# Contiguous weight blocks for the prompt's last stages, and cache pages with two keys to a partition

## The chip, the cores and the metric

The kernel runs on one core of a Trainium2 chip. The metric is device time in microseconds (us) of one execution. Engines are TensorE (PE in the profile, PEld for its weight loads), VectorE (DVE), ScalarE (ACT), GpSimd (POOL) and SyncE (SP). The core's 16 DMA engines move data between device memory and the on-chip memory of 128 partitions. DMAs are issued from SP (queue q1), from ScalarE (q10) and, for gathers by index, from POOL (q0).

## The reference, cut to what matters

One layer of a decoder in float32, for a prompt of 1,024 tokens and 8 sequences of 4 new tokens. Three attention branches are gated and merged, then a product-key expert layer ("peer") follows, then a norm.

```
merged = sigmoid(g0) * (o_mla @ w_o_mla) + sigmoid(g1) * (o_dil @ w_o_dil) + sigmoid(g2) * (o_mem @ w_o_mem)
h = x + merged @ w_out              # the gates g0, g1, g2 are xn @ the last 3,072 columns of w_in
q = rmsnorm(h) @ w_peer_q           # scores against sub keys, top 16, 128 experts a token
h = h + sum_k gelu(x . u[e_k]) * gate_k * v[e_k]
```

For the new tokens the first branch reads a paged cache: 64 pages a sequence, chosen by a page table, each of 128 keys of 288 numbers (256 latent, 32 rotary). Scores against all 8,192 past keys go through one softmax, and the weighted sum of the latents is the result. No past key is masked.

## The kernel before, in words

The first part (to about 1,330 us) computes projections and the prompt's attention and leaves its results in device memory. From there on everything lives in `peer_experts` (line 2274). Its main work is a pipeline of turns: a tile of 128 tokens has 32 turns, and in each turn POOL issues four gathers of 128 rows of U (L2415) and four of V (L2434), each row 4,096 bytes to one partition. VectorE multiplies the U rows with the tokens (L2533, the "dots"), TensorE sums the V rows (L2655). There are two slots for U and two for V.

Beside it run four side streams, each with a part for SP, ScalarE, VectorE and TensorE: `prompt_tail_streams`, `sample_latent_streams`, `sample_window_streams` and `sample_tail_streams`. All streams yield the time, in turns, at which their next step is due, and `in_time` merges them, while the program is built, into one order of instructions for each engine. On the chip an engine works through that order; what waits holds up all that stands behind it.

`prompt_tail_streams` (line 1980) has two passes of 512 tokens. Each has 24 gate products (8 blocks of 128 columns by 3 branches: L2105 for the gate, L2108 for the branch's output weights), then the product with w_out (L2133), then queries (L2159) and scores (L2170). The gate weights `wg` and branch weights `wo` of a step are loaded by SP (L2053, L2054) into a ring of three slots, the query weights `wq` (L2083) into another ring of three; scores are stored at L2035. In the first pass the queries of its first tile of 128 tokens come ahead of those of its other three, so that experts can be chosen early; the first pass ends before the gathers begin, the second runs beside them. A load of gate weights picks 128 of w_in's columns, so a partition receives 8 runs of 512 bytes; so do the query weights, and the branch weights with 4 or 2 runs.

`sample_latent_streams` (line 1119) goes through the paged cache in 64 chunks. A chunk is 4 sequences by 2 pages. SP loads the pages of two of its sequences and ScalarE those of the other two (`load_pages`, L1163 to L1177), into `kv`, a ring of four chunks, after a wait for the chunk that used the slot before (`attended`). A page of 128 keys by 1,152 bytes goes one key to a partition: `kv[u][:, bb, g, :]` is all 128 partitions, sequence `bb`, page `g` of the pair. TensorE turns the tiles (L1234, L1237), ScalarE and VectorE copy them (L1349, L1422), then come scores (L1249, L1252), the softmax and the weighted sum (L1262, L1270).

```
kv = [sb(f"kv{u}", [P, RB, PG, ROW]) for u in range(KB)]
wg = [part(u * D, D).rearrange("p (k n) -> p k n", k=KD) for u in range(RW)]
wo = [part(3 * D + u * TB, TB).rearrange("p (k n) -> p k n", k=4) for u in range(RW)]
wq = [late[:, u * D:(u + 1) * D].rearrange("p (k n) -> p k n", k=KD) for u in range(3)]
```

Of the kernel before, what the change touches and what calls it, by code (L numbers as in the profile page):

```python
# [15 lines left out]
ds = bass.ds  # L16

P = 128
D = 1024
# [10 lines left out]
KD = D // P  # L30
# [14 lines left out]
C_GATE = C_MEM + HM * EM  # L45
PROJ = C_GATE
HP, NK, QH, TOPK = 8, 128, 128, 16
# [1071 lines left out]
def sample_latent_streams(nc, a, r, table, sb, banks, sems, start, per, before):  # L1119
# [4 lines left out]

    PG, RB = 2, 4
    W = PG * P
    NC = N_PAGES // PG
    ROUNDS = DB // RB
    CHUNKS = ROUNDS * NC
    QR = H_MLA * DT  # L1130
# [8 lines left out]
    kv = [sb(f"kv{u}", [P, RB, PG, ROW]) for u in range(KB)]  # L1139
    krot = sb("krot", [P, PG, RB, ROPE])  # L1140
    kT_all, kp = sb("kT", [P, RB, 2, W]), sb("kp", [P, W])
    kT = [kT_all[:, bb, :, :] for bb in range(RB)]

    w = kv[KB - 1].rearrange("p b g c -> p (b g c)")[:, 0:2 * H_MLA * P].rearrange("p (k h c) -> p k h c", k=2, h=H_MLA)
    wukT = kT_all[0:NOPE].rearrange("p b k c -> p (b k c)").rearrange("p (h c) -> p h c", h=H_MLA)
    nm, nb, al = sb("nm", [P, 1]), [sb(f"nb{u}", [P, 1]) for u in range(2)], sb("al", [P, 1])
    lc, l = sb("lc", [P, 1]), sb("l", [P, 1])
    p, pT = sb("p", [P, W]), sb("pT", [P, PG, P])
    lat, latT = sb("lat", [P, KV_LORA]), sb("latT", [P, 2, H_MLA, RB * DT])
# [6 lines left out]
    kv_loaded = sems(" ".join(f"kv_loaded{u}" for u in range(KB)), 0)  # L1156
    turned, copied = (s.turned0, s.turned1), (s.copied0, s.copied1)
    N_LOADED = 16 * (9 + DB)

    ST = NC + 1  # L1160
    begin = lambda q: start + per * q + (q // NC) * 2 * per

# [5 lines left out]
    def load_pages(eng, q, seqs):  # L1168
        rd, n, u = q // NC, q % NC, q % KB
        pages = [(bb, g, eng.value_load(table[0:1, (rd * RB + bb) * N_PAGES + n * PG + g:(rd * RB + bb) * N_PAGES + n * PG + g + 1],  # L1170
                                        min_val=0, max_val=POOL_PAGES - 1)) for bb in seqs for g in range(PG)]
        if q >= KB:
            eng.wait_ge(s.attended, (q - KB) // NC * ST + (q - KB) % NC + 1)
        elif q == KB - 1:
            eng.wait_ge(s.w_turned, 4)
        for bb, g, page in pages:
            eng.dma_start(kv[u][:, bb, g, :], a.cache_mla[ds(page, 1), :, :].squeeze(0)).then_inc(kv_loaded[u], 16)  # L1177

    def sync(sp):
        yield start - 6 * per  # L1180
# [25 lines left out]
    def tensor(pe):  # L1206
# [33 lines left out]
        def scores(q):  # L1240
            rd = q // NC
            done = (q + 1) * UNITS
            pe.wait_ge(copied[0], (done + 1) // 2)
            pe.wait_ge(copied[1], done // 2)
            if q == 0:
                pe.wait_ge(s.q_ready, 2 + DB)
            if q:
                pe.wait_ge(s.probs_ready, rd * ST + q % NC)
            pe.matmul(psc[:, 0:W], qrot[rd][:, :, :, :].rearrange("p b h t -> p (b h t)"), kp[:, :], start=True, stop=False)  # L1249
            for k in range(2):  # L1250
                for bb in range(RB):
                    mm = pe.matmul(psc[bb * QR:(bb + 1) * QR, 0:W], qlat[:, k, rd * RB + bb, :, :].rearrange("p h t -> p (h t)"),  # L1252
                                   kT[bb][:, k, :], start=False, stop=(k == 1))
            mm.then_inc(s.scores_ready, 1)
# [80 lines left out]
    def scalar(act):  # L1335
        def copies():
            for q in range(CHUNKS):
                for i in range(UNITS):
# [9 lines left out]
                    dst = kp[:, :] if i == 0 else kT[(i - 1) // 2][:, (i - 1) % 2, :]  # L1348
                    act.copy(dst, bank[b][:, 0:W]).then_inc(copied[b], 1)  # L1349

        def exponents():
            for rd in range(ROUNDS):
                for n in range(ST):
# [9 lines left out]
                    if n < NC:  # L1363
                        act.activation(p, psc[:, 0:W], ACT.Exp, bias=nb[1 - n % 2][:, :], scale=MLA_SCALE,
                                       accum_out=lc[:, :]).then_inc(s.probs_ready, 1)
# [614 lines left out]
def prompt_tail_streams(nc, a, r, sb, banks, sems, starts, per):  # L1980
# [4 lines left out]
    TB = SEQ // 2  # L1985
    NB = TB // P
    N = KD * 3
    RW = 3
# [7 lines left out]
    part = lambda at, n: second[:, at:at + n]  # L1996
    wg = [part(u * D, D).rearrange("p (k n) -> p k n", k=KD) for u in range(RW)]
    wo = [part(3 * D + u * TB, TB).rearrange("p (k n) -> p k n", k=4) for u in range(RW)]
# [4 lines left out]
    late = first[:, 0:2 * KD, :].rearrange("p k n -> p (k n)")  # L2003
    wq = [late[:, u * D:(u + 1) * D].rearrange("p (k n) -> p k n", k=KD) for u in range(3)]
# [8 lines left out]
    w_loaded = sems(" ".join(f"w_loaded{u}" for u in range(RW)), 0)  # L2013
    wq_loaded = sems(" ".join(f"wq_loaded{u}" for u in range(3)), 0)
    x_loaded = sems("x_loaded0 x_loaded1", 0)
    gates = a.w_in[:, C_GATE:].rearrange("(k p) (b n) -> p k b n", p=P, b=3)
    branches = ((a.w_o_mla, 0, 4), (a.w_o_dil, 4, 2), (a.w_o_mem, 6, 4))
    wqv = a.w_peer_q.rearrange("(k p) n -> p k n", p=P)

    items = [(0, c, 0, 1, starts[1] + per * 0.5 * c) for c in range(2 * HP)]  # L2020
    items += [(0, c, 1, NB, starts[2] + per * 0.9 * c) for c in range(2 * HP)]
# [9 lines left out]
    def store(sp, i):  # L2031
        z, c, t0, t1, _ = items[i]
        sp.wait_ge(s.scores_copied, i + 1)
        rows = a.scores[z * TB + t0 * P:z * TB + t1 * P, c, :]
        sp.dma_start(rows.rearrange("(t p) n -> p t n", p=P), sc[i % 2][:, 0:t1 - t0, :]).then_inc(scores_stored[i % 2], 16)  # L2035

    def sync(sp):
        for z in range(PASSES):
            yield start_of(z) - 3 * per
            if z:  # L2040
                for sem in scores_stored:
                    sp.wait_ge(sem, 8 * 2 * FIRST)
                sp.wait_ge(s.h_stored, 16 * NB)
                sp.wait_ge(s.xn_stored, 16 * NB)
            sp.dma_start(xT, a.xT_h[z]).then_inc(s.loaded, 16)
            sp.dma_start(oT, a.oT_h[z]).then_inc(s.loaded, 16)
            for m in range(N):
                c, b, M = m // 3, m % 3, z * N + m
                yield g_at(z, m) - 2.5 * per
                if M >= RW:  # L2050
                    sp.wait_ge(s.product_ready, M - RW + 1)
                w, _, kk = branches[b]
                sp.dma_start(wg[M % RW], gates[:, :, b, c * P:(c + 1) * P]).then_inc(w_loaded[M % RW], 16)  # L2053
                sp.dma_start(wo[M % RW][:, 0:kk, :], w.rearrange("(k p) n -> p k n", p=P)[:, :, c * P:(c + 1) * P]).then_inc(w_loaded[M % RW], 16)  # L2054
            yield g_at(z, N - 1) + 1.3 * per
            sp.wait_ge(s.product_ready, (z + 1) * N)
            for c in range(2):
                sp.dma_start(wo_out[:, c, :, :], a.w_out.rearrange("(k p) n -> p k n", p=P)[:, :, c * TB:(c + 1) * TB]).then_inc(s.wout_loaded, 16)
            sp.dma_start(gain, a.g_ffn.partition_broadcast(P)).then_inc(s.gain_loaded, 16)
            for t in range(2):  # L2060
                sp.dma_start(h[t], a.x[rows_of(z, t), :]).then_inc(x_loaded[t], 16)
            for t in range(NB):
                T_ = z * NB + t
                yield o_at(z, t) + 2.2 * per
                sp.wait_ge(s.h_ready, 2 * T_ + 2)
                sp.dma_start(a.h[rows_of(z, t), :], h[t % 2]).then_inc(s.h_stored, 16)
                sp.wait_ge(s.xn_ready, T_ + 1)
                sp.dma_start(a.xn2[rows_of(z, t), :], xn).then_inc(s.xn_stored, 16)
                if t + 2 < NB:
                    sp.wait_ge(s.h_stored, 16 * T_ + 16)  # L2070
                    sp.dma_start(h[t % 2], a.x[rows_of(z, t + 2), :]).then_inc(x_loaded[t % 2], 16)
            yield o_at(z, NB - 1) + 2.25 * per
            sp.wait_ge(s.out_ready, (z + 1) * 2 * NB)
            sp.dma_start(keys, a.peer_sub_keys.rearrange("c n e -> n c e")).then_inc(s.keys_loaded, 16)
            free = o_at(z, NB - 1) + 2.25 * per
            mine = of_pass(z)
            for group in [mine[n:n + 2 * HP] for n in range(0, len(mine), 2 * HP)]:
                for i in group:
                    c = items[i][1]
                    yield max(items[i][4] - 1.9 * step(i) * per, free)  # L2080
                    if i - mine[0] >= 3:
                        sp.wait_ge(s.q_ready, i - 2)
                    sp.dma_start(wq[i % 3], wqv[:, :, c * QH:(c + 1) * QH]).then_inc(wq_loaded[i % 3], 16)  # L2083
                    if i - group[0] >= 4:
                        store(sp, i - 4)
                free = items[group[-1]][4] + 1.5 * step(group[-1]) * per
                yield free
                for i in group[-4:]:
                    store(sp, i)
# [614 lines left out]
def build(nc, i, outs):  # L2704
# [4 lines left out]
    a = Dram()  # L2709
# [15 lines left out]
    a.w_o_mem = i["w_o_mem"]  # L2725
    a.w_out = i["w_out"]
    a.g_ffn = i["g_ffn"]
    a.w_peer_q = i["w_peer_q"]
    a.peer_sub_keys = i["peer_sub_keys"]
    a.peer_u = i["peer_u"]  # L2730
# [33 lines left out]
    with ExitStack() as whole, nc.semaphore("old_rows_stored") as old_rows_stored, nc.semaphore("new_rows_stored") as new_rows_stored, \  # L2764
# [16 lines left out]
        with ExitStack() as ctx:  # L2781
            own = lambda n, shape: ctx.enter_context(nc.sbuf_tensor(n, shape, F32))
            xT = own("xT", [P, KD, T])
            with ExitStack() as early:
                w_in = [early.enter_context(nc.sbuf_tensor(f"w_in{u}", [P, KD, PROJ // 8], F32)) for u in range(2)]
# [94 lines left out]
    }  # L2880

# [27 lines left out]
```

## Time and profile before

| what | value |
|---|---|
| median of 3 runs | 5,270.25 us (5,268.97 to 5,271.53) |
| the profiled execution | 5,276.93 us |
| its span, first to last instruction | 5,275.3 us |
| busy: PE / DVE / POOL / ACT | 3,295.0 / 2,496.8 / 2,106.5 / 582.4 us |
| moved by the DMA engines | 1,544.92 MB in 666,319 packets |
| of it gathers and other POOL DMAs (q0) | 1,110.68 MB |
| SP's queue (q1) / ScalarE's queue (q10) | 329.21 MB / 102.27 MB |

Engines overlap, so busy times add up to more than the span. Rows of the page with 40 digits or numbers cut the span, or the window asked for, in 40 equal slices. "DMA" rows give the busy share of the DMA engines in tenths (9 is 90% or more), GB/s what they moved. A queue's share is the time that its packets took, as a share of 16 engines over the window; time in which a packet is held up counts as busy. A packet is one contiguous run; besides those with data there are small ones that report completion.

### The profile page before, as it was taken

The numbers are of one execution on the slowest core, as the hardware profiler recorded it, in microseconds if no ns is written. First come the engines' busy times: TensorE is split into PE (matmuls) and PEld (weight loads), VectorE is DVE, ScalarE is ACT, GpSimd is POOL, SyncE is SP. The second block draws the span as 40 slices with busy tenths as digits, with TensorE's granted clock in tenths as the row PEclk, the third lists the DMA queues.
The fourth block names the chain that finished last, engine by engine and source line by source line (L and its number), as shares of the span: only waits on it lengthen the run. The fifth ranks groups of instructions, "written<-read, shape, count | busy, mean of one in ns | idle before, by whom it ended". The sixth has DMA issues, their size and how long they took to land.

```text
span 5275.3 us, 51934 instructions
## 1 busy us (share of the span) xinstructions
PE 3295.0 (62%) x16372; PEld 1574.0 (30%) x16372; DVE 2496.8 (47%) x5985; ACT 582.4 (11%) x1547; POOL 2106.5 (40%) x2221
## 2 busy tenths in 40 slices
PE   6699646797798798667366665666432363433335
PEld 3355335575345443223122222222100141100000
DVE  2011334545111587554566666565675653556520
ACT  1000122322001001000011211211100010000000
POOL 0000100100000145665655555555565554677766
PEclk8899877998898899888578787777655656655667
DMA  5912533202424599999999999999899999999999
GB/s 195 315 58 73 194 115 111 69 24 57 128 68 160 196 338 335 405 410 387 380 386 367 382 377 365 378 377 375 314 411 377 408 410 417 407 401 409 398 372 365
DMA packets 666319, 1544.92 MB, mean 293 GB/s; under 512 B 71737, under 2 KB 351769, under 8 KB 663690
## 3 DMA queue, kind: packets, MB, share of 16 engines
q0 software_dynamic: 305664, 1110.68, 53.9%
q1 hardware_dynamic: 305466, 329.21, 18.9%
q10 hardware_dynamic: 54960, 102.27, 5.7%
q8 instruction: 109, 1.79, 0.1%
q14 instruction: 120, 0.98, 0.1%
HBM read 1472.92 MB, written 117.67 MB: 302 GB/s over the span
## 4 chain that ended last, share of the span: by engine, by line
PE 20%; DMA 18%; DVE 16%; POOL 10%; issue 6%; SPq 3%; ACT 1%; ACTq 0%; DVEq 0%; POOLq 0%
DVE peer_ub L2533 11%; DMA peer_ub<-in_peer_u,peer_eid 10%; PE peer_acc L2655 6%; POOL peer_ub L2415 5%; POOL peer_vb L2434 4%; PE peer_bank L2105 3%; DMA peer_vb<-in_peer_v,peer_eidT 3%; PE peer_bank L2159 3%; PE peer_bank L1237 2%; PE peer_bank L2133 2%; SPq L1545 1%; DMA peer_arena<-in_w_peer_q 1%; PE peer_ptu L1270 1%; DMA peer_arena<-in_cache_dil 1%; DMA peer_arena<-in_w_out 1%
## 5 line engine op out<-in xcount | busy, mean ns | idle before, releaser
L2415 POOL DMA_INDIRECT peer_ub<-in_peer_u,peer_eid x1024 | 993.1, 970 | 1406.4 <-DVE peer_act_in L2533 665.2
L2533 DVE CUSTOM_DVE_ANT_0 peer_ub<-peer_ub,peer_xp 128x1024 f32<-128x1024 f32 x1056 | 1225.7, 1217 | 628.7 <-DMA peer_ub<-in_peer_u,peer_eid 586.4
L2655 PE MATMUL peer_acc<-peer_vb,peer_Z 128*32 128x512 f32 x4000 | 782.3, 924 | 915.6 <-DMA peer_vb<-in_peer_v,peer_eidT 911.1
L2434 POOL DMA_INDIRECT peer_vb<-in_peer_v,peer_eidT x1000 | 969.3, 969 | 429.7 <-issue 278.2
L2655 PEld LDWEIGHTS peer_acc<-peer_vb,peer_Z 128*32 128x32 f32 x4000 | 141.8, 147 | 1390.1 <-DMA peer_vb<-in_peer_v,peer_eidT 1032.8
L268 PE MATMUL proj_acc<-w_in,xT 128*128 128x436 f32 x1152 | 426.7, 533 | 45.0 <-DMA w_in<-in_w_in 41.7
L2105 PE MATMUL peer_bank<-peer_arena 128*128 128x512 f32 x768 | 353.2, 614 | 76.5 <-issue 29.5
L1237 PE MATMUL peer_bank<-ident,peer_arena 128*128 128x128 f32 x1024 | 215.4, 318 | 213.2 <-DVE peer_arena L1422 164.2
L268 PEld LDWEIGHTS proj_acc<-w_in,xT 128*128 128x128 f32 x1152 | 220.2, 192 | 251.3 <-issue 246.2
L488 POOL TENSOR_TENSOR lat_ytmp<-lat_y,lat_ytab 128x192 f32<-128x192 f32 x36 | 21.3, 592 | 642.5 <-DMA lat_ytab<-in_rope_dil 640.4
L2159 PE MATMUL peer_bank<-peer_arena 128*128 128x128 f32 (+2 forms) x768 | 245.8, 476 | 17.9 <-DMA peer_arena<-in_w_peer_q 17.9
L287 DVE COPY proj_o<-proj_acc 128x436 f32<-128x436 f32 x72 | 44.1, 612 | 428.5 <-PE proj_acc L268 428.5
L1349 ACT COPY peer_arena<-peer_bank 128x256 f32<-128x256 f32 x384 | 134.4, 374 | 904.1 <-PE peer_bank L1234 505.4
L2105 PEld LDWEIGHTS peer_bank<-peer_arena 128*128 128x128 f32 x768 | 150.6, 198 | 271.7 <-issue 271.6
L1237 PEld LDWEIGHTS peer_bank<-ident,peer_arena 128*128 128x128 f32 x1024 | 123.4, 156 | 340.5 <-DVE peer_arena L1422 174.4
L1422 DVE COPY peer_arena<-peer_bank 128x256 f32<-128x256 f32 x192 | 81.2, 423 | 290.2 <-PE peer_bank L1237 289.9
L2159 PEld LDWEIGHTS peer_bank<-peer_arena 128*128 128x128 f32 x768 | 132.1, 202 | 124.8 <-issue 73.2
L2438 POOL MEMSET peer_Z<- 128x4096 f32 x1 | 3.5, 3512 | 329.6 <-POOLq L2816 329.6
L2133 PE MATMUL peer_bank<-peer_arena 128*128 128x512 f32 x256 | 118.6, 621 | 21.0 <-DMA peer_arena<-in_w_out 21.0
L1249 PE MATMUL peer_psc<-peer_arena 128*128 128x256 f32 x128 | 56.6, 532 | 94.7 <-DVE peer_arena L1422 48.5
L2558 DVE TENSOR_TENSOR peer_h<-peer_acc,peer_h 128x512 f32<-128x512 f32 x18 | 11.6, 685 | 194.6 <-PE peer_acc L2655 194.6
L1252 PE MATMUL peer_psc<-peer_arena 128*32 128x256 f32 x1024 | 87.5, 470 | 0.0
(407 smaller groups left out, 3970.2 us busy)
## 6 DMA issues: line engine op xcount, KB each, us to landing
peer_arena<-in_w_in SPq DMA_DIRECT2D x72, 512.0 KB, 5.2
peer_arena<-in_cache_mla ACTq DMA_DIRECT2D x256, 144.0 KB
peer_arena<-in_cache_mla SPq DMA_DIRECT2D x256, 144.0 KB
peer_arena<-in_w_peer_q SPq DMA_DIRECT2D x64, 512.0 KB, 6.3
out<-in_cache_dil ACTq DMA_DIRECT2D x8, 4088.0 KB, 87.7
peer_arena<-in_cache_dil SPq DMA_DIRECT2D x144, 128.0 KB, 16.6
peer_ub<-in_peer_u,peer_eid POOLq DMA_INDIRECT x1024
peer_vb<-in_peer_v,peer_eidT POOLq DMA_INDIRECT x1000
```

What stands on the lines that cost most here:

```text
L268: mm = pe.matmul(acc[n % 2][:, 0:chunk], xT[:, k, t * P:(t + 1) * P], wt[u][:, k, :], start=(k == 0), stop=(k == KD - 1))
L1237: mm = pe.transpose(bank[b][:, at], kv[q % KB][:, bb, g, k * P:(k + 1) * P], r.ident)
L1252: mm = pe.matmul(psc[bb * QR:(bb + 1) * QR, 0:W], qlat[:, k, rd * RB + bb, :, :].rearrange("p h t -> p (h t)"), kT[bb][:, k, :], start=Fal ...
L1349: act.copy(dst, bank[b][:, 0:W]).then_inc(copied[b], 1)
L1422: dve.tensor_copy(kT[(i - 1) // 2][:, (i - 1) % 2, :], bank[b][:, 0:W]).then_inc(copied[b], 1)
L2105: mm = pe.matmul(pg[M % 2][:, :], wg[M % RW][:, k, :], xT[:, k, :], start=(k == 0), stop=(k == KD - 1))
L2133: mm = pe.matmul(pg[c][:, :], mT[:, k, t * P:(t + 1) * P], wo_out[:, c, k, :], start=(k == 0), stop=(k == KD - 1))
L2159: mm = pe.matmul(pg[i % 2][:, 0:(t1 - t0) * P], wq[i % 3][:, k, :], x2T[:, k, t0 * P:t1 * P], start=(k == 0), stop=(k == KD - 1))
L2415: pool.indirect_dma_start(ub[n % RING_U][e][:, :], None, a.peer_u, bass.IndirectOffsetOnAxis(ap=at, axis=0)).then_inc(u_loaded[n % RING_U] ...
L2434: pool.indirect_dma_start(rows[e][:, :], None, a.peer_v, bass.IndirectOffsetOnAxis(ap=eidT[t % 2][:, token:token + 1], axis=0)).then_inc(l ...
L2533: ins = dve.tensor_tensor_reduce(out=ub[n % RING_U][e][:, :], in0=ub[n % RING_U][e][:, :], in1=xp[:, :], scale=1.0, scalar=0.0, op0=ALU.mu ...
L2655: mm = pe.matmul(acc[c][e * NS:(e + 1) * NS, :], Z[:, e, j, :], rows[e][:, c * 512:(c + 1) * 512], start=(j == 0), stop=(j == V_TURNS(t) - 1))
```

## The change

Five new inputs are laid out on the host before the launch: for each block of 128 columns of the gates, of the three branches' output weights and of the query weights, one block in which each partition's numbers lie one after the other. The loads at L2053, L2054 and L2083 read these blocks, into the same places and in the same order inside them. A page of the cache is loaded into 64 partitions: keys 2p and 2p+1 of page `g` go to partition 64g+p, as one run of 2,304 bytes. The first of the pair of pages fills the lower 64 partitions and the second the upper 64. The third index of `kv` then tells the even from the odd keys, and the tiles that TensorE turns hold the 256 keys of the two pages in another order. Loads, waits, rings and due times stay as they are; so do the copies of these weights that the new tokens' own stage (L1836) loads from the old arrays.

```diff
@@ sample_latent_streams
     PG, RB = 2, 4
     W = PG * P
+    HALF = P // PG
...
         for bb, g, page in pages:
-            eng.dma_start(kv[u][:, bb, g, :], a.cache_mla[ds(page, 1), :, :].squeeze(0)).then_inc(kv_loaded[u], 16)
+            eng.dma_start(kv[u][g * HALF:(g + 1) * HALF, bb, :, :], a.cache_mla[ds(page, 1), :, :].squeeze(0).rearrange("(p j) c -> p j c", j=PG)).then_inc(kv_loaded[u], 16)
@@ prompt_tail_streams
-    gates = a.w_in[:, C_GATE:].rearrange("(k p) (b n) -> p k b n", p=P, b=3)
-    branches = ((a.w_o_mla, 0, 4), (a.w_o_dil, 4, 2), (a.w_o_mem, 6, 4))
-    wqv = a.w_peer_q.rearrange("(k p) n -> p k n", p=P)
+    branches = ((a.o_mla_blocks, 0, 4), (a.o_dil_blocks, 4, 2), (a.o_mem_blocks, 6, 4))
...
-                w, _, kk = branches[b]
-                sp.dma_start(wg[M % RW], gates[:, :, b, c * P:(c + 1) * P]).then_inc(w_loaded[M % RW], 16)
-                sp.dma_start(wo[M % RW][:, 0:kk, :], w.rearrange("(k p) n -> p k n", p=P)[:, :, c * P:(c + 1) * P]).then_inc(w_loaded[M % RW], 16)
+                blocks, _, kk = branches[b]
+                sp.dma_start(part(M % RW * D, D), a.gate_blocks[c, b]).then_inc(w_loaded[M % RW], 16)
+                sp.dma_start(part(3 * D + M % RW * TB, kk * P), blocks[c]).then_inc(w_loaded[M % RW], 16)
...
-                    sp.dma_start(wq[i % 3], wqv[:, :, c * QH:(c + 1) * QH]).then_inc(wq_loaded[i % 3], 16)
+                    sp.dma_start(late[:, i % 3 * D:(i % 3 + 1) * D], a.query_blocks[c]).then_inc(wq_loaded[i % 3], 16)
@@ the host, before the launch
+def column_blocks(w, n):
+    rows, cols = w.shape
+    return w.reshape(rows // P, P, cols // n, n).transpose(2, 1, 0, 3).reshape(cols // n, P, rows // P * n)
...
+        "gate_blocks": column_blocks(layer["w_in"][:, C_GATE:], P).reshape(3, KD, P, D).transpose(1, 0, 2, 3),
+        **{f"o_{n}_blocks": column_blocks(layer[f"w_o_{n}"], P) for n in ("mla", "dil", "mem")},
+        "query_blocks": column_blocks(layer["w_peer_q"], QH),
```

## Rows read from the trace of the kernel before

**Rows 1.** The page: the DMA engines in 40 slices of the span.

```profile
DMA  5912533202424599999999999999899999999999
```

**Rows 2.** 4,700 to 5,000 us: DMA in 40 slices, queue q0, longest waits.

```profile
GB/s 410 410 410 410 410 409 409 410 409 409 410 409 409 410 411 409 409 409 410 409 409 409 409 410 411 410 409 409 410 374 358 409 329 365 413 410 410 410 410 408
...
q0 software_dynamic: 33280, 121.18, 102.0%
...
PE peer_acc L2655 <- DMA peer_vb<-in_peer_v,peer_eidT: 204.1, 30, 9.1
...
DVE peer_ub L2533 <- DMA peer_ub<-in_peer_u,peer_eid: 120.8, 27, 7.8
```

**Rows 3.** 2,600 to 3,700 us: DMA queues, the chain's shares, waits for gathers.

```profile
DMA packets 165332, 414.20 MB, mean 377 GB/s; under 512 B 18364, under 2 KB 82759, under 8 KB 164986
...
q0 software_dynamic: 91640, 333.70, 79.0%
q1 hardware_dynamic: 37387, 42.36, 11.0%
q10 hardware_dynamic: 36215, 37.10, 10.0%
...
by line: DVE peer_ub L2533 25.9%; PE peer_acc L2655 19.6%; issue 9.3%; PE peer_bank L1237 8.8%; PE peer_ptu L1270 4.5%; PE peer_psc L1252 3.3%; PE peer_psc L1249 2.4%; DMA peer_vb<-in_peer_v,peer_eidT 2.1%; DVE peer_arena L1422 2.0%; ACT pe
...
PE peer_acc L2655 <- DMA peer_vb<-in_peer_v,peer_eidT: 19.4, 3, 10.0
DVE peer_ub L2533 <- DMA peer_ub<-in_peer_u,peer_eid: 15.7, 2, 10.3
```

**Rows 4.** ScalarE's issues of page loads: duration ns min/median/max, first and last start.

```profile
L1177 ACTq DMA_DIRECT2D peer_arena<-in_cache_mla x256: 339/356/1220, 2591.1 to 3696.1; - x128
```

**Rows 5.** Loads into 32 partitions; engines by stretch, the last columns DMA share, GB/s.

```profile
L2370 SPq DMA_DIRECT2D peer_x<-xn_scratch x4: 302/414/426, 4670.0 to 4671.2; - x4
...
4624.00:4628.00 4.00, 0.32 (x4) 0.00 (x0) 0.57 (x1) 0.00 (x0) 2.81 (x3) 0.92 1.03 291
...
4664.00:4672.00 8.00, 3.91 (x18) 0.68 (x10) 4.61 (x21) 3.45 (x5) 6.16 (x7) 0.50 1.03 410
4673.40:4678.60 5.20, 3.64 (x16) 0.68 (x16) 3.32 (x7) 1.49 (x2) 1.36 (x3) 0.50 1.04 285
...
4220.50:4226.00 5.50, 4.33 (x24) 4.04 (x21) 3.26 (x5) 1.08 (x2) 2.56 (x3) 0.63 1.02 417
```

**Rows 6.** Waits for w_peer_q (us, times); chain and timeline in pass one; DMA issues.

```profile
  PE peer_bank L2159: 17.9, 9
...
1667.45 5.78 DMA peer_arena<-in_w_peer_q
...
1718.18 7.00 PE L2159 MATMUL peer_bank<-peer_arena 128*128 128x384 f32 x13 [4.84 <-DMA peer_arena<-in_w_peer_q]
...
nx_x<-in_x SPq DMA_DIRECT2D x9, 512.0 KB, 3.6
```

**Rows 7.** 1,850 to 2,090 us: DMA queues q0 and q1, the chain's shares.

```profile
q0 software_dynamic: 16958, 61.76, 70.4%
q1 hardware_dynamic: 33213, 18.02, 25.6%
...
by line: DMA peer_ub<-in_peer_u,peer_eid 39.4%; DVE peer_ub L2533 30.8%; POOL peer_ub L2415 17.4%; issue 7.9%; DVE peer_jx L2454 1.3%; DVE peer_S L2489 1.0%; DVE peer_num L2490 1.0%; DVE peer_S L2487 0.9%; DVE peer_arena L2220 0.5%; DVE pee
```

**Rows 8.** 2,345 to 2,480 us: DMA in 40 slices, queue q1, the chain.

```profile
GB/s 407 413 404 415 404 414 409 410 408 403 410 408 410 411 412 390 369 410 416 420 410 409 401 301 183 232 402 382 357 410 412 408 410 408 406 417 415 411 408 409
DMA packets 28010, 53.11 MB, mean 393 GB/s; under 512 B 1694, under 2 KB 17113, under 8 KB 27876
...
q1 hardware_dynamic: 15895, 8.94, 21.5%
...
2386.27 10.17 SPq L2035
2396.49 30.12 DMA peer_arena<-in_w_peer_q
```

More of the change, by code:

```diff
@@ L2727, in build @@
     a.g_ffn = i["g_ffn"]
+    a.gate_blocks = i["gate_blocks"]
+    a.o_mla_blocks = i["o_mla_blocks"]
+    a.o_dil_blocks = i["o_dil_blocks"]
+    a.o_mem_blocks = i["o_mem_blocks"]
+    a.query_blocks = i["query_blocks"]
     a.w_peer_q = i["w_peer_q"]
```

## The prediction, made before the change was run

> **What bounds the kernel now.** I read the page's head first [rows 1]: from about 1,850 us on the DMA engines are marked 9 in nearly every slice, while TensorE, the busiest engine of the table, is busy for 62% of the span. Up to there the change touches only one stretch of prompt work, from 1,338 us. A full DMA row does not yet say that transfers set the pace, so I asked each stage which wait ends last. At the end, with gathers alone [rows 2], 121.18 MB in 300 us is the ceiling: about 410 GB/s in most slices, 102.0% of 16 engines. VectorE waited 120.8 us for rows of U there and TensorE 204.1 us for rows of V. In the stage of the paged cache, 2,600 to 3,700 us [rows 3], the same gathers were waited for 15.7 and 19.4 us only, out of 1,100, and the chain is dots, sums and transposes: this stage is paced by its compute streams, with the DMA close behind. Its slack: 333.70 MB of gathers at 410 GB/s are 814 us, queues q1 and q10 took 11.0% and 10.0% of 1,100 us, 231 us; 1,045 us in all, so **55 us** (5%) of the stage are not needed by the DMA.
>
> **Part 1, pages.** 512 pages of 147,456 B are 75.5 MB. The number of DMAs, and the 356 ns that one takes to issue [rows 4], stay, so issuing costs nothing new. TensorE, ScalarE and VectorE get the same tiles with the 256 keys of a chunk in another order; a softmax over all of them doesn't mind. Two things change on the DMA engines.
>
> The packets: 1,152 B to a row of a page become 2,304 B. Queue q10 carried pages alone: 10.0% of 16 x 1,100 us for 37.10 MB is 54.7 ns for one page row with its share of completion writes [rows 3]. A gathered row of 4,096 B took 102.0% of 16 x 300 us over 29,585 rows, 165.5 ns [rows 2]. On the line between them 2,304 B take 98 ns. 65,536 x 54.7 / 16 = 224 us become 32,768 x 98 / 16 = 201 us: **23 us less** of transfer time.
>
> The width: a page now fills 64 partitions, not 128. No load of before does that beside gathers; the nearest are two loads into 32 partitions near the end, L2356 and L2370 [rows 5]. Just before the second of them the engines moved 410 GB/s; in the 4 us of the first 291, in the 5.2 us of the other four (which fill one quarter after the other) 285, with the DMA still marked busy. The same tile loaded into 128 partitions at 4,220 us ran at 417. So a narrow load drags what moves beside it too. The Trainium skill has this rule on the page "SBUF — State Buffer", section "Door 1: The DMA port swizzle": transfer speed depends on how many of the 16 ports the partitions reach, and 64 partitions reach no more than 32 do. By that rule the 32-partition rows are the right neighbours, and the trace agrees, with 291 and 285 against 410 GB/s.
>
> My value takes 288 GB/s while pages are in flight. If the three busy queues take turns, each pair of 2,304 B packets goes with one gathered row, so a chunk of 8 pages (1.18 MB) brings 1.05 MB of gathers with it: 2.23 MB, 5.4 us at 410 and 7.7 us at 288, 2.3 us more, x 64 chunks = **147 us**. The demand rises by 147 - 23 = 124 us; 55 us of it fill the slack, and **+69 us** remain. Ends: below, no loss; the 23 us then shorten transfers that hardly anybody waits for, at most 10 us gained. Above, the loss per narrow byte: (410 - 285) GB/s x 5.2 us is 1.6 us of transfer for 0.52 MB, so 75.5 MB lose 229 us, and 229 - 23 - 55 = +151 us. Page loads run up to four chunks ahead, so their own lateness costs nothing; what is late is gathers, and behind them the dots and sums that stand in order with the attention's work.
>
> **Part 2, weights in the first pass.** Gate products are bound by TensorE there: the weight loads hide behind them, and if they were late the products would be. Queries wait: L2159 waited 17.9 us for w_peer_q, 9 times, over both passes [rows 6], and the chain holds a load of 5.78 us from issue to landing. A contiguous load of the same 512 KB took 3.6 us (nx_x), 2.2 us less. One wait of 4.84 us stands before the second group of the first pass; that one loses 2 us at most, and of the other 13 us, spread over both passes, a few belong here. I take **-4 us**; ends 0 and -10.
>
> **Part 3, weights in the second pass**, beside gathers. From 1,850 to 2,090 us q1 took 25.6% of 240 us, 61 us, for 33,213 packets [rows 7]. As blocks: 3,072 rows of 4,096 B at 165.5 ns, 2,048 of 2,048 B at 88 and 1,024 of 1,024 B at 50 (same line) are 46 us, 15 us less. But the chain is the loop of one U turn, gather, DMA (39.4%), dots, POOL; and a gathered row that took turns with a 512 B packet now takes turns with one eight times as long. Before, each of 942 gathered rows per engine could be held by one 29.6 ns packet, 28 us in all; now by up to 46 us. Ends -15 and +18; I take **-3 us**. From 2,345 to 2,480 us [rows 8] the stage moved 393 GB/s, against the ceiling; 16 query loads go from 1,024 packets at 29.2 ns to 128 at 165.5 ns, 30 to 21 us of transfer, -9 us. The dip to 301, 183 and 232 GB/s comes when TensorE sits in a 30.12 us wait for w_peer_q and the gathers behind it stop: three slices of 3.4 us that lost 4 us. SP's own issues of 10 us (L2035) are the backlog of 512 B packets, which goes as well. I take **-15 us**; ends -25 and 0.
>
> **The sum.** 69 - 4 - 3 - 15 = +47 us on the profiled 5,276.93 us is 5,324; that execution stands 6.7 us above the median of 5,270.25, so the prediction is **5,317 us**.
>
> **Rivals.** *Faster: narrow pages cost nothing or little.* The 32-partition loads were few and read few rows, so their slowness may come from the source, or pages on two queues may spread over the two halves by themselves, since each queue alternates between them. If at most the slack and the saving are eaten (a loss below 78 us), the pages' part is 0 and -22 us remain: 5,248 us. For it: the stage waits for compute, not for gathers [rows 3]. Against: quarters that alternated in the same way still ran at 285 [rows 5]. The Trainium skill, "Perfetto Trace Analysis", section "DMA Optimizations", says that transfers under 2 KB carry large overhead and that bigger ones can improve throughput much. By that rule this rival wins; the trace shows the overhead at 54.7 ns for 1,152 B against 98 worked out for 2,304, which is only 23 us. Chance 0.30.
> *Cancelling:* a loss near 100 us, two thirds of mine, gives 100 - 23 - 55 = +22 us, which the weights take back: 5,270 us, 0.12.
> *Slower still:* the loss goes by bytes, +151 - 22 = +129: 5,399 us; that is in the slower side's 0.58, with some 0.08. So is the case that the pages' pairs of rows are not joined into one packet, which takes the 23 us back: 5,340 us.
> My forecast has the other 0.50 of that side. It decides against the faster rival at a loss of 78 us on 64 chunks, 1.2 us each.
>
> **How the numbers follow.** A measurement of this kernel tells 0.2%, 10.5 us, from no change. The forecast and the slower cases give slower 0.58; the cancelling case 0.12 for within; the faster rival 0.30. The range must take in that rival's 5,248 and the forecast up to a loss of about 220 us: 5,242 to 5,390. The likeliest case's own range is 5,285 to 5,390.
>
> **What would show it.** Right: in the paged stage DMA packets of q1 and q10 halve, GB/s falls below 377, the stage takes longer than before, and the waits of L2533 and L2655 for gathers rise from 15.7 and 19.4 us to far more. Wrong: those waits stay, and the stage keeps its 1,100 us. For the weights: L2159's 17.9 us fall, the dip at 2,425 us and the long SP issues go, and the stage from 1,850 us keeps its length within 15 us. If that stage grows, the taking of turns was underrated; if the second pass shrinks by much more than 18 us, the packets' price was.

## The result and the profile after

The changed kernel took **5,393.91 us** (median of 4 runs, 5,390.91 to 5,398.31), the kernel before 5,270.89 us on the same chip: a ratio of **1.0227, interval 1.0212 to 1.0241**. It is slower, as the forecast had it, but by 123 us where the forecast said 47, and 4 us above the top of the range. The profiled execution stands at 5,390.91 us with a span of 5,389.3 us.

The page of the changed kernel: the DMA engines and what they moved in 40 slices (135 us each), and from its list of groups that of the query products (busy us, mean ns, then the idle time before them and what ended it).

```profile
DMA  5812624103224799999999999999899999999999
GB/s 202 297 56 71 228 76 125 54 23 117 80 95 161 259 321 347 413 413 404 342 332 341 340 346 343 335 338 332 304 406 378 409 412 414 412 397 409 399 375 360
...
L2159 PE MATMUL peer_bank<-peer_arena 128*128 128x128 f32 (+2 forms) x768 | 238.6, 466 | 7.4 <-DMA peer_arena<-in_query_blocks 7.4
```

The marks of the DMA row look as before [rows 1]; the row under it tells the difference. From the 20th slice to the 28th, 2,560 to 3,770 us, the engines are marked 9 and move 332 to 346 GB/s. That plateau is the paged stage. L2159's 17.9 us of waiting for query weights [rows 6] are 7.4 us.

The paged stage of the changed kernel, 2,600 to 3,750 us, first the DMA queues (packets, MB, share of 16 engines):

```profile
DMA packets 124840, 389.51 MB, mean 339 GB/s; under 512 B 17179, under 2 KB 17179, under 8 KB 124499
...
q0 software_dynamic: 86462, 314.84, 78.0%
q1 hardware_dynamic: 19730, 39.48, 12.8%
q10 hardware_dynamic: 18563, 34.22, 12.1%
```

The chain's shares in the same stretch:

```profile
by line: DMA peer_vb<-in_peer_v,peer_eidT 32.0%; DMA peer_ub<-in_peer_u,peer_eid 14.1%; DVE peer_ub L2533 11.9%; PE peer_acc L2655 10.4%; issue 7.2%; POOL peer_ub L2415 4.2%; POOL peer_vb L2434 3.6%; PE peer_bank L1239 2.9%; PE peer_ptu L12
```

And the waits for gathers (us, times, longest):

```profile
PE peer_acc L2655 <- DMA peer_vb<-in_peer_v,peer_eidT: 65.7, 26, 10.9
DVE peer_ub L2533 <- DMA peer_ub<-in_peer_u,peer_eid: 64.3, 24, 22.3
```

Against [rows 3]: gathers and pages together move at 339 instead of 377 GB/s, with the queues' shares at 102.9% instead of 100.0%. So the engines are busy for longer with the same bytes. The chain, of dots, sums and transposes before, is gathers for 46%, and VectorE and TensorE wait 64.3 and 65.7 us for them, where it was 15.7 and 19.4. The packets halved as foreseen, and each got slower: 34.22 MB are 14,853 page packets of 2,304 B, and 12.1% of 16 x 1,150 us over them is **150 ns** (98 forecast); a gathered row took 78.0% of 16 x 1,150 us over 76,865 rows, 187 ns (171 before, from [rows 3]).

The traces also keep every packet by itself, and these records tell which gathers lost. Through the whole paged stage, a gathered row that moved while a page packet was in flight on some engine took 231 ns in the mean in the changed kernel (24,771 rows), one with no page packet in flight 166 ns (58,316 rows). Before, both took 169 to 170 ns. Page packets were in flight for 634 us of the changed kernel's stage, and meanwhile the engines moved 281 GB/s; in the rest of it they moved 398. Before, it was 379 and 374.

How long the stage is can be read from the page loads' own rows: issue durations (ns, least, median, most) and the first and last start.

```profile
L1179 ACTq DMA_DIRECT2D peer_arena<-in_cache_mla x256: 475/491/1602, 2578.4 to 3808.8; - x128
L1179 SPq DMA_DIRECT2D peer_arena<-in_cache_mla x256: 468/469/1357, 2578.5 to 3808.5; - x128
```

From the first to the last load 1,230.4 us went by, against 1,105.0 us [rows 4]: **+125.4 us**, all of the loss and a little more. By the medians, 123 us apart, everything else together is 2 us shorter; the two profiled spans lie 114.0 us apart, so between these two executions it is 11 us shorter. The issue of one load takes longer too, 491 ns on ScalarE against 356.

The second pass's queries in the changed kernel, 2,345 to 2,480 us (DMA in 40 slices, q1):

```profile
GB/s 415 411 418 415 416 407 420 417 411 415 411 416 410 416 416 411 412 420 415 408 415 420 411 409 416 420 403 417 418 416 407 428 410 415 412 410 418 414 410 410
DMA packets 20205, 55.88 MB, mean 414 GB/s; under 512 B 1775, under 2 KB 7407, under 8 KB 20071
...
q1 hardware_dynamic: 7528, 9.67, 19.4%
```

And its stores of scores at L2035 (issue ns: least, median, most):

```profile
L2035 SPq DMA_DIRECT2D scores_scratch<-peer_arena x48: 319/374/437, 1671.8 to 2514.9; - x48
```

The dip to 183 GB/s [rows 8] is gone, and with it SP's 10 us issues: the longest store now takes 437 ns to issue.

### The profile page after: what moved, and what is told of

It is laid out like the page before. It is cut to its first block, busy times and chain, and to the rows that moved or that the text cites. A ratio compares the mean times of both kernels' runs of the same rounds, so it can differ in the third digit from the quotient of the medians.

```text
span 5389.3 us, 51934 instructions
## 1 busy us (share of the span) xinstructions
PE 3324.2 (62%) x16372; PEld 1577.6 (29%) x16372; DVE 2497.6 (46%) x5985; ACT 582.8 (11%) x1547; POOL 2108.9 (39%) x2221
## 4 chain that ended last, share of the span: by engine, by line
DMA 28%; PE 16%; POOL 12%; DVE 11%; issue 6%; SPq 2%; ACT 0%; ACTq 0%; DVEq 0%; POOLq 0%
DMA peer_ub<-in_peer_u,peer_eid 14%; DMA peer_vb<-in_peer_v,peer_eidT 11%; DVE peer_ub L2533 8%; POOL peer_ub L2415 6%; POOL peer_vb L2434 4%; PE peer_acc L2655 4%; PE peer_bank L2105 3%; PE peer_bank L2159 2%; PE peer_bank L2133 2%; SPq L1547 1%; POOL peer_ub L2434 1%; DMA peer_arena<-in_cache_dil 1%; DMA peer_arena<-in_w_out 1%; PE peer_bank L1239 1%; PE peer_ptu L2108 1%
## 5 line engine op out<-in xcount | busy, mean ns | idle before, releaser
L2655 PE MATMUL peer_acc<-peer_vb,peer_Z 128*32 128x512 f32 x4000 | 807.7, 951 | 972.9 <-DMA peer_vb<-in_peer_v,peer_eidT 968.5
L2159 PE MATMUL peer_bank<-peer_arena 128*128 128x128 f32 (+2 forms) x768 | 238.6, 466 | 7.4 <-DMA peer_arena<-in_query_blocks 7.4
L2159 PEld LDWEIGHTS peer_bank<-peer_arena 128*128 128x128 f32 x768 | 129.3, 198 | 112.7 <-issue 74.7
```

The lines of the kernel that those rows point to most:

```text
L2159: mm = pe.matmul(pg[i % 2][:, 0:(t1 - t0) * P], wq[i % 3][:, k, :], x2T[:, k, t0 * P:t1 * P], start=(k == 0), stop=(k == KD - 1))
L2655: mm = pe.matmul(acc[c][e * NS:(e + 1) * NS, :], Z[:, e, j, :], rows[e][:, c * 512:(c + 1) * 512], start=(j == 0), stop=(j == V_TURNS(t) - 1))
```

## The experiments

Ratios are to the kernel before, run beside each set on the same chip; its median was 5,275 to 5,278 us there, so the ratios are compared, not the times. For the page loads three theories stood against each other: **A**, the half of the partitions that is being filled is crowded; **B**, 64 partitions at a time are too few, wherever they lie; **C**, the larger packets hold up the gathers that take turns with them. In the diffs, `<page>` stands for `a.cache_mla[ds(page, 1), :, :].squeeze(0)`, and `...` for code left out. Unless it is said otherwise, rows of the paged stage are those from 2,700 to 3,600 us.

### Which part costs: the weights alone, the pages alone

`e1_weights`: the changed kernel with the page load of before.

```diff
-            eng.dma_start(kv[u][g * HALF:(g + 1) * HALF, bb, :, :], <page>.rearrange("(p j) c -> p j c", j=PG))
+            eng.dma_start(kv[u][:, bb, g, :], <page>)
```

> The weight blocks of the change alone; the pages go one key to a partition over 128 partitions, as before. Theory: the weight blocks gain what the changed kernel shows ahead of the paged stage, where its turn 72 is 12.6 us earlier than before (the first gather 9.8 us earlier, given back until turn 40, and 12 us won with the queries), and the whole loss lies in the pages: 5,258 us, between 5,250 and 5,266. Rival: the blocks' long packets hold up gathers in the paged stage's neighbourhood too, so part of the 123 us is theirs: over 5,275 us.

Measured: 1.0002 (0.9989 to 1.0014). The theory's 5,258 us fell: the weights' blocks are worth nothing as a whole, -6 to +7 us.

`e2_pages` is the opposite, the kernel before with the new page load alone.

> The pages of the change alone, two keys to a partition; the weights are loaded as before. Theory: the pages cost 125 us in the paged stage (turn 72 to turn 168 of the changed kernel: from 12.6 us early to 112.8 us late): 5,396 us, between 5,388 and 5,406; gathers are then waited for in that stage and the DMA moves 335 to 345 GB/s. Rival, that the loss needs both parts: under 5,350 us.

Measured: 1.0234 (1.0215 to 1.0254). The pages are the whole loss; the weights have no part in it, which the rival of e1_weights had given them. What about the pages costs, the next runs ask.

### Packets or partitions: e4_small and e5_wide

`e4_small` keeps the pages in 64 partitions and gives up the large packets: the ring is laid out with the two keys of a partition apart, so that they are two runs of 1,152 B.

```diff
-    kv = [sb(f"kv{u}", [P, RB, PG, ROW]) for u in range(KB)]
+    kvb = [sb(f"kv{u}", [P, PG, RB, ROW]) for u in range(KB)]
+    kv = [t.rearrange("p g b c -> p b g c") for t in kvb]
...
```

> The changed kernel, with the ring of pages laid out so that the two keys of a partition do not lie beside each other: the same number of loads into 64 partitions, but packets of 1,152 B again. Theories A and B (width): no better than the changed kernel's 5,394 us, and up to 23 us worse for the packets: 5,385 to 5,420 us. Theory C (packet size): back to the weight blocks' gain alone, 5,250 to 5,275 us.

Measured: 1.0251 (1.0229 to 1.0273), as slow as the change with twice its packets. `e5_wide` does the reverse: packets of 2,304 B into all 128 partitions. It needs two pages that lie side by side, so it reads other keys than the table names, with half as many loads, and tells of the transfers alone.

```diff
...
-        for bb, g, page in pages:
-            eng.dma_start(kv[u][g * HALF:(g + 1) * HALF, bb, :, :], a.cache_mla[ds(page, 1), :, :]...)
+        for bb, page in pages:
+            eng.dma_start(kv[u][:, bb, :, :], a.cache_mla[ds(page, 2), :, :].rearrange("g (q j) c -> (g q) j c", j=PG))...
...
```

> The changed kernel, but each page load takes two neighbouring pages of the pool at once, from the first one's page of the table: 128 partitions of 2,304 B, half as many loads (other keys are read than the table names). Theory A (the loss comes of where the 64 partitions lie) and theory B (64 partitions at a time is too few, wherever they lie): no narrow load is left, so the loss goes: ratio to before 0.994 to 1.004, and 370 GB/s or more in 2,700 to 3,600 us. Theory C (large packets hold up the others): still 1.015 or more, 350 GB/s or less.

Measured: 0.9996 (0.9984 to 1.0007). The DMA of e5_wide:

```profile
DMA packets 105277, 337.74 MB, mean 375 GB/s; under 512 B 11698, under 2 KB 11698, under 8 KB 104955
```

The kernel before moves 376 GB/s in the same 900 us. C is refuted by both: the loss belongs to the 64 partitions, not to the packets.

### How much of it: e6_half and e3_halves

`e6_half` leaves ScalarE's pages one key to a partition over 128 and makes SP's narrow.

> The changed kernel, but the ACT queue's page loads are as before (one key to a partition, 128 partitions), only SP's are narrow: half of the narrow bytes. The transfer that is lost goes by narrow bytes, about 200 us for all of them, so 100 us, of which the slack of the stage (55 us) and the larger packets (12 us) take 67: about +35 us, ratio 1.004 to 1.010. Rival (the slack of the stage was not there, the end goes in proportion): about +62 us, ratio 1.011 to 1.014.

Measured: 1.0074 (1.0054 to 1.0094), +39 us; from the first page load to the last, 46 us more than before, where the change took 125. Half of the narrow bytes cost about a third of the loss. So the first microseconds lost fall into slack, and the rest do not, as the theory had it.

`e3_halves` lets SP fill only lower halves and ScalarE only upper ones.

```diff
-    def load_pages(eng, q, seqs):
+    def load_pages(eng, q, seqs, halves=range(PG)):
...
-                                        ...) for bb in seqs for g in range(PG)]
+                                        ...) for bb in seqs for g in halves]
...
-                load_pages(sp, q, [bb])
+                load_pages(sp, q, [2 * bb, 2 * bb + 1], [0])
...
-                    load_pages(act, q, [bb])
+                    load_pages(act, q, [2 * bb - RB, 2 * bb - RB + 1], [1])
```

> The changed kernel, with the first page of each pair (lower 64 partitions) always on SP's queue and the second (upper 64) always on ScalarE's, so that both halves are being filled at any moment; the same DMAs, packets and widths. Theory A (both queues fill the same half at the same time, and that half's way into memory is overloaded): the loss goes mostly, 5,258 to 5,290 us, over 365 GB/s in the paged stage. Theory B (a load into 64 partitions is slow whatever the other queue does): within 15 us of the changed kernel's 5,394 us, about 339 GB/s. Theory C (packets of 2,304 B hold up gathers, width is innocent): also about 5,394 us.

Measured: 1.0126 (1.0111 to 1.0142), between both theories: nearly half of the loss goes. It was the first sign that it matters *which* 64 partitions are filled at the same time.

`e11_swapped` keeps the queues' sequences and only turns ScalarE's order inside a pair round, with the same new argument `halves`.

```diff
-                    load_pages(act, q, [bb])
+                    load_pages(act, q, [bb], (1, 0))
```

> The changed kernel, but the ACT queue loads the upper half's page of each pair first, SP the lower half's as before, so that two loads in flight side by side tend to fill different halves. Theory A (half of the partitions is crowded): part of the loss goes, as it did with SP always lower and ACT always upper: ratio to before 1.008 to 1.017. Rival (the two queues drift, and the order of a pair decides nothing; only a queue that stays on its half helps): 1.019 to 1.026.

Measured: 1.0161 (1.0141 to 1.0182), at the upper end of theory A and below its rival's: some of the loss goes, less than in e3_halves.

### Which partitions: e8_spread and e12_middle

`e8_spread` changes one index. A page fills every second partition of all 128.

```diff
-            eng.dma_start(kv[u][g * HALF:(g + 1) * HALF, bb, :, :], ...
+            eng.dma_start(kv[u][g:P:PG, bb, :, :], ...
```

> The changed kernel, each page into every second partition of all 128 instead of the lower or the upper 64: the same 64 partitions, bytes, packets and loads. Theory A (half of the partitions lies behind half of the ways into the memory, and the two queues crowd it): the loss goes, ratio to before 0.995 to 1.004, 370 GB/s or more in 2,700 to 3,600 us. Theory B (64 partitions at a time is too few, wherever they lie): as the change, 1.018 to 1.027, about 340 GB/s.

Measured: 1.0004 (0.9993 to 1.0014). The same 64 partitions' worth of bytes, the same packets, and the loss is gone. The same 900 us, 2,700 to 3,600, in three runs. The DMA of e4_small:

```profile
DMA packets 120444, 302.07 MB, mean 336 GB/s; under 512 B 13385, under 2 KB 60277, under 8 KB 120121
...
q10 hardware_dynamic: 26373, 27.01, 11.8%
```

The DMA of e3_halves:

```profile
DMA packets 102405, 318.13 MB, mean 353 GB/s; under 512 B 14159, under 2 KB 14159, under 8 KB 102078
...
q10 hardware_dynamic: 15678, 28.91, 11.5%
```

The DMA of e8_spread:

```profile
DMA packets 108333, 337.17 MB, mean 375 GB/s; under 512 B 14942, under 2 KB 14942, under 8 KB 108001
...
q0 software_dynamic: 74288, 270.53, 78.4%
...
q10 hardware_dynamic: 16480, 30.39, 9.3%
```

The chain's shares in e8_spread:

```profile
by line: DVE peer_ub L2533 26.7%; PE peer_acc L2655 20.0%; PE peer_bank L1239 9.0%; issue 8.7%; PE peer_ptu L1272 5.0%; PE peer_psc L1254 3.3%; PE peer_psc L1251 2.3%; DVE peer_arena L1424 2.0%; ACT peer_arena L1351 1.8%; DVE peer_ix L2454 
```

And its page loads (issue ns, first and last start):

```profile
L1179 ACTq DMA_DIRECT2D peer_arena<-in_cache_mla x256: 482/491/1555, 2578.6 to 3686.2; - x128
```

The GB/s go from 336 over 353 to 375, and the lead of the chain is back with the dots (26.7%), as before [rows 3]; V's gathers, which led it in the changed kernel, are gone from its head. In e8_spread a page packet took 9.3% of 16 x 900 us over 13,190 packets, **101.5 ns** (150 in the change), and a gathered row 171 ns. Packet by packet, rows beside pages are no slower here than others: 168 and 171 ns. The last row is a control: with the same slow issue of 491 ns as the change, the stage is 1,107.6 us from first to last load, so the issues were not the loss. This is A against B: B fell.

A spread load differs from a block in more than one way. `e12_middle` starts from e6_half (ScalarE wide, 1.0074) and keeps blocks of neighbouring partitions on SP, but begins them elsewhere.

```diff
+            if bb >= RB // 2:
+                eng.dma_start(kv[u][:, bb, g, :], <page>)
+            elif g == 0:
+                eng.dma_start(kv[u][32:96, bb, :, :], <page>.rearrange("(p j) c -> p j c", j=PG))
+            else:
+                eng.dma_start(kv[u][0:32, bb, :, :], <page>.rearrange("(p j) c -> p j c", j=PG)[0:32])
+                eng.dma_start(kv[u][96:128, bb, :, :], <page>.rearrange("(p j) c -> p j c", j=PG)[32:64])
...
```

> The run with ACT's pages wide and SP's narrow (1.0074 there), but of SP's pages every first goes to the 64 neighbouring partitions in the middle, 32 to 95, and every second to the outer quarters, 0 to 31 and 96 to 127, as two loads. Theory A (partitions 0 to 63 share one half of the ways into the memory, 64 to 127 the other): the middle block reaches both halves, so only the quarters still lose, about 50 us of transfer, which the slack of the stage holds: ratio to before 0.999 to 1.004. Rival (64 neighbouring partitions crowd the memory wherever they begin): 1.006 to 1.010.

Measured: 1.0008 (0.9999 to 1.0017). The DMA of e12_middle:

```profile
DMA packets 123468, 338.12 MB, mean 376 GB/s; under 512 B 16627, under 2 KB 42989, under 8 KB 123135
...
q0 software_dynamic: 74502, 271.28, 80.1%
q1 hardware_dynamic: 19230, 35.57, 11.7%
q10 hardware_dynamic: 29659, 30.38, 10.8%
```

The DMA of e6_half:

```profile
DMA packets 117039, 323.47 MB, mean 359 GB/s; under 512 B 14426, under 2 KB 40071, under 8 KB 116709
```

The waits for gathers in e6_half:

```profile
PE peer_acc L2658 <- DMA peer_vb<-in_peer_v,peer_eidT: 12.9, 7, 6.1
...
DVE peer_ub L2536 <- DMA peer_ub<-in_peer_u,peer_eid: 8.1, 8, 2.4
```

Among the waits of e12_middle in that stretch none is for a gather. The same number of narrow bytes costs no time when half of them go to a block that crosses partition 64 and the rest to both outer quarters. Some transfer is still lost, and the slack takes it up: the three queues' shares are 102.6% of the engines, and a gathered row beside page packets took 181 ns, where it was 194 in e6_half and 168 in e8_spread. That it is the quarters that lose it, as the theory says, no view shows. The Trainium skill, page "SBUF — State Buffer", section "Door 1: The DMA port swizzle", says that partitions 0 to 63 are reached through eight of sixteen ports and 64 to 127 through the other eight, and that neighbours inside a half fill the same eight. By that rule every second partition, and 32 to 95, reach all sixteen; both runs agree, with 1.0004 and 1.0008.

### The weights, taken apart

e1_weights had gained nothing, though the dip at 2,425 us was gone there too. `e7_gates` is e1_weights with the second pass's gates and branch weights loaded from the old arrays.

```diff
+                if z == 0:
                     sp.dma_start(part(M % RW * D, D), a.gate_blocks[c, b])...
                     sp.dma_start(part(3 * D + M % RW * TB, kk * P), blocks[c])...
+                else:
+                    w = (a.w_o_mla, a.w_o_dil, a.w_o_mem)[b]
+                    sp.dma_start(wg[M % RW], gates[:, :, b, c * P:(c + 1) * P])...
+                    sp.dma_start(wo[M % RW][:, 0:kk, :], w.rearrange("(k p) n -> p k n", p=P)[:, :, c * P:(c + 1) * P])...
```

> Pages as before and the new weight blocks, but the second pass's gates and branches (1,850 to 2,090 us) come from the old arrays in 512-B packets again. Theory (the 4,096-B weight packets hold up the gathers there, which costs 10 us, and the query blocks win 12): 10 us better than the weights alone, ratio to before 0.996 to 0.999. Rival (the packets of the gates are nothing, the weights alone are 1.000 for other reasons): 0.9995 to 1.002.

Measured: 0.9980 (0.9968 to 0.9992). That is 12 us better than e1_weights, give or take 9. Both from 1,850 to 2,090 us. The DMA queues of e1_weights:

```profile
q0 software_dynamic: 16436, 59.85, 70.5%
q1 hardware_dynamic: 6180, 16.57, 18.6%
```

Its dots' waits for rows of U:

```profile
DVE peer_ub L2533 <- DMA peer_ub<-in_peer_u,peer_eid: 43.4, 23, 5.8
```

Its engines in this stretch (the last columns: TensorE's clock, DMA share, GB/s):

```profile
1850.00:2090.00 240.00, 210.93 (x468) 91.40 (x467) 196.19 (x426) 14.82 (x23) 112.59 (x112) 0.95 0.89 319
```

The DMA queues of e7_gates:

```profile
q0 software_dynamic: 17131, 62.37, 71.2%
q1 hardware_dynamic: 33808, 18.36, 25.7%
```

Its dots' waits for rows of U:

```profile
DVE peer_ub L2539 <- DMA peer_ub<-in_peer_u,peer_eid: 33.1, 18, 4.3
```

Its engines:

```profile
1850.00:2090.00 240.00, 213.18 (x479) 92.74 (x478) 203.02 (x439) 17.39 (x27) 122.75 (x121) 0.94 0.97 337
```

With blocks, q1 needs 18.6% of the engines instead of 25.7%, and yet 59.85 MB of gathers come through instead of 62.37, 4% fewer, while the engines are busy for 0.89 of the time instead of 0.97. The dots wait 43.4 us for rows instead of 33.1. Transfer was saved where nobody was short of it, and the gathers came later. This pair stands near the ends of what the fourteen traces show: the waits are 36.6 to 43.4 us in the nine with these blocks in the second pass, 30.2 to 35.7 in the five with the old arrays. From the first gather of U rows to the 193rd, which lie on both sides of that stretch, POOL needed 467 to 473 us in the nine and 460 to 462 in the five, **8.5 us** more in the mean. That the gathers stood behind packets of 4,096 B fits these rows; the taking of turns itself no view shows.

`e10_queries` changes the query weights alone, in both passes, in the kernel before.

> The kernel before with nothing changed but the query weights, which come as blocks in both passes. Theory (all that the weights win is won by the queries): ratio to before 0.996 to 0.999. Rival (the first pass's gates had a share in it): 0.9995 to 1.001.

Measured: 0.9981 (0.9971 to 0.9991), the same as e7_gates: all that the weights are seen to win, the queries win. A share of the first pass's gates is not seen; the intervals leave room for some 8 us either way. `e9_both` joins e7_gates with the spread pages.

> The spread pages of the run before together with the weights of the run that kept the second pass's gates in small packets. Theory (spread pages cost nothing and save nothing, since the stage is paced by its compute streams; the weights win 12 us): ratio to before 0.996 to 0.999. Rival (the 23 us of packet time saved come through): 0.993 to 0.996.

Measured: 0.9989 (0.9980 to 0.9998). The spread pages add nothing to it, and the rival, 0.993 to 0.996, fell. The best version is e10_queries or e7_gates, not to be told apart, 0.2% below the kernel before, at the edge of what such a measurement tells; the change's other parts are of no use in any form tried.

## Why the prediction was right and wrong

**The bound was read rightly.** The paged stage had little room on the DMA, and gathers became its bound, with the waits where they were foreseen.

**Part 1, the width: right mechanism, too small; with the slack, the step that failed.** The rate was right: "288 GB/s while pages are in flight" was 281. The bytes at that rate were too few. That "each pair of 2,304 B packets goes with one gathered row" gave 2.23 MB in 7.7 us a chunk, and 147 us lost. The packet records show one and a half rows to a pair, 24,771 beside the pages instead of 16,384, so 2.8 MB in 9.9 us a chunk; at 288 against 410 GB/s that loses 184 us. The two dearer packets, by the mean over the stage, come to the same: 32,768 page packets x (150 - 101.5) ns / 16 are 99 us, and 82,200 gathered rows (76,865 by 1,230 / 1,150 of time) x (187 - 171) ns / 16 are another 81 us: **180 us**, 2.4 us per narrow MB. It lies between the 147 and the 229 of the loss by bytes. The rows that lost are those beside pages, 231 ns; those without a page in flight, 166 ns, lost nothing. Why more rows than one to a pair move beside the pages stays open.

**The slack was 30 to 40 us, not 55.** "Its slack" mixed two measures, gathers at 410 GB/s and the other queues by their share of the engines. By shares alone the stage stood at 100.0% [rows 3], and the changed one is full at 102.9%: 2.9% of 1,100 us, 32 us. This is an estimate: by e4_small's three queues, 104.0% together, it would be 44. The ceiling of 102.0% [rows 2] would have given 22 us ahead of any run. The **packets** gave 16 us (two of 54.7 ns against 101.5 ns in e8_spread, x 32,768 / 16), not 23. Then 180 - 16 - 32 = 132 us, against 125.4 measured; for half of the bytes 90 - 8 - 32 = 50, against 46 from the first page load to the last in e6_half. So the pages' +69 was short by 33 us of width, 23 of slack and 7 of packets, 63 in all, 7 more than is missing. That a page's arrival itself is hidden held: with spread pages nothing is lost.

**"Issuing costs nothing new" was wrong and harmless.** ScalarE's issue rose from 356 to 491 ns, SP's to 469; 256 x 135 ns are 35 us of ScalarE's queue. e8_spread has it as well and is no slower.

**Parts 2 and 3, weights: -22 us forecast, nothing measured.** The queries of the second pass were right: -15 forecast; from the 257th gather of U rows to the 289th POOL needed 107.0 us before and 94.5 after, -12.5, and the dip and the long issues went. One row was misread on the way: the 30.12 us of [rows 8] are a load's way from issue to landing, not a wait of TensorE. L2159 waited far less in that stretch (us, times, longest):

```profile
PE peer_bank L2159 <- DMA peer_arena<-in_w_peer_q: 9.9, 3, 3.7
```

These 9.9 us are gone in the changed kernel. The first pass's -4 can't be told: L2159's waits there went from 8.0 us to 7.4 only, and the first gather began between 1,798 and 1,814 us in the eleven traces with all of the first pass's blocks, against 1,811.5 before. e10_queries has 0.9981, -10 us (-5 to -15), for both passes together. The gates of the second pass failed: -3 taken, from ends of -15 and +18; the step from e7_gates to e1_weights, 1.0002 over 0.9980, is +12 us (3 to 21), and 8.5 by the gathers' own starts. The prediction had written "if that stage grows, the taking of turns was underrated", and the rows fit that. 56 us missing in the pages' part (125 against 69) and 20 in the weights' (2 us won instead of 22) make the 76 us between +47 and +123.

**The rivals.** *Slower still*, 5,399 us, was nearest, by errors that cancel: its loss of 229 us was too high, its slack and its weights too good. All the same the range ended too soon: the terms that were unsure nearly all erred to one side, and its top had a bad end of the loss only, none of slack and weights. *Faster* fell: that "each queue alternates" did not spread the load over the halves. Both queues go through them in the same order; with the order turned round (e11_swapped), or a queue to a half (e3_halves), 1.0227 became 1.0161 and 1.0126. Packets of 2 KB and more, which the Trainium skill, "Perfetto Trace Analysis", section "DMA Optimizations", holds to be the better ones, were had in e5_wide and e8_spread, and brought no time: the 16 us are not on the path of a stage that its compute streams pace. That the pairs are *not joined* was wrong: the packets halved.

**Open.** Why filling both halves at once, a queue to each, gives back only some of the loss (e3_halves) was not settled; rows beside its pages still took 212 ns. A queue that stays on one half may crowd it for a moment even so; no run took the bursts apart. That the ports of the halves are what is crowded rests on the page cited above; the runs show which partitions cost, not why.

## What to carry to other kernels

Before a load is made narrower for the sake of larger packets, ask which partitions it fills while others move: here the same load over every second partition cost no time beside gathers that kept the engines nearly full, where halves cost 2.4 us of transfer per MB. Slack on a busy DMA is read in one measure, the engines' share against the share that they reach when full (here 100.0% against 102 to 104%), not from two. What moves beside a slow transfer has to be counted too: the rate was forecast well, and the bytes at that rate were not. And saved transfer time is worth only what a late transfer was worth: blocks helped the queries, for which TensorE waited, and harmed the gathers beside the gates, where the DMA engines had time to spare.

## What the runs showed of the hardware that was not expected

- 64 partitions are not a width as such: 0 to 63 by turns with 64 to 127 took 1.0227, every second one 1.0004, and with half of the pages narrow, by turns at 32 to 95 and in the outer quarters, it was 1.0008 where halves had 1.0074 (each the time of the whole kernel against before).
- A narrow load slows its neighbours nearly as much as itself: 81 of the 180 us lay in gathers into all 128 partitions, and only in those that moved beside pages, 231 against 166 ns a row.
- The issue of a page load took 356 ns into [128 x 1,152 B], 491 ns into [64 x 2 x 1,152 B], spread or not, and 345 ns for twice the bytes in e5_wide.
- Fewer and larger packets on one queue made another queue's gathers later: 43.4 us of waits against 33.1, at a DMA share of 0.89 against 0.97, and 8.5 us over 192 gathers in the mean of fourteen traces.
